# A fused decoder trunk: the first modulation quarter in two eighths, and input projection groups visited by single weight pieces

## The chip, the cores and the metric

The kernel runs on one core of a Trainium2 chip. The metric is the device time of one execution in microseconds. A core has TensorE (matmuls), VectorE, ScalarE, GpSimd and SyncE, each with its own instruction stream, joined by semaphores; DMA queues move data between HBM and the on-chip memory. Here SyncE issues all weight loads.

## The reference

Four residual layers on x (256 tokens x 2048), in f32:

```python
for layer in range(DEPTH):                       # DEPTH = 2
    mod = (silu(c) @ ada_w[layer] + ada_b[layer])    # 2048 -> 6 x 2048
    sh_m, sc_m, g_m, sh_f, sc_f, g_f = split(mod, 6)
    h = rmsnorm(x, norm_mix[layer]) * (1 + sc_m) + sh_m
    mix = attn_sgu_mixer(h, ...) if layer == 0 else short_conv_mixer(h, ...)
    x = x + g_m * mix
    h = rmsnorm(x, norm_ffn[layer]) * (1 + sc_f) + sh_f
    x = x + g_f * swiglu(h, ...)                 # D_FF = 5632
return rmsnorm(x, final_norm)
```

The first mixer projects h with w_in (2048 x 5632: 11 column groups of 512 for q, k, v, u, vg), runs 12 heads of dilated attention and 4 spatial gating groups, and projects back with w_out.

## The kernel before, in words

**Pieces and units.** Each f32 weight matrix is read in pieces of 256 rows x 512 columns (0.5 MB). SyncE loads a piece into one of 8 slots of `raw`. ScalarE makes its rounded high part (`hi_piece`, `whi`, 6 slots, L595), VectorE the low part (`lo_piece`, `wlo`, L965). TensorE then does three matmuls for each 128 rows and each half of the tokens (t = 0, 1): high x high, high x low, low x high. Two pieces make a unit, 24 matmuls of 512 columns. Units are numbered through the kernel: 0 to 43 the input projection, 44 to 59 the output projection, from `U_F0` = 60 the first FFN, then the convolution layer and the second FFN. SyncE, ScalarE and VectorE each run over the same unit numbers, ahead of TensorE: at unit u they load, split and subtract pieces 2u+4 and 2u+5.

**Visits.** A group of 512 output columns is accumulated in one of two pairs of PSUM banks, in turn. In the input projection the quarters k of the contraction become ready one after the other, so all 11 groups are first visited with k = 0 alone, eight of them then once for each k. A visit ends with an eviction of its bank into `kept` or `vtok` (`evict`, L623). A later visit of the same group is seeded: ScalarE writes the kept sums back into the bank before it begins (`seed`, L629). `keep_visit(v, t)` does the eviction of visit v and the seed of visit v + 2. TensorE's `begin` waits for the seed, or for the eviction of visit v - 2.

**Modulation.** `ADA` lists blocks of 1024 columns of ada_w. For each of them, 16 rows of tiles come through 6 slots (`ADA_SLOTS`); VectorE multiplies one by its column of silu(c) and adds it to `acc` (L989 the first, L993 the others); TensorE adds up the partitions with `reduce_cols` (L1475), VectorE adds the bias (`keep_cols`, L1011) and forms the gain (`quarter_gain`, L1035). The first four blocks hold 512 columns of shift and the same 512 of scale, a quarter q each. A load waits for the sum of the row six before it (`summed(sp, a - ADA_SLOTS)`). How many rows are loaded and summed by unit u is a hand-written table, `ADA_PACE`. SyncE's queue is in order: at unit u it issues the two pieces and then that unit's rows. VectorE's loop does `lo_next(n, 0)`, `lo_next(n, 1)`, then bookkeeping, then `ada_ops(n)`.

**The first norm.** x is squared and summed on ScalarE (L635), scaled (`norm_xn`, L656), turned by TensorE (`norm_turn`, L1512), scaled and shifted (`norm_scaled`, L669, 128 columns each), and split into high and low (L680, L690, L1055). `norm_front` does the first two blocks of 128 features of a quarter, `norm_back` the other two. Quarters 1 to 3 are reduced after units 9, 17 and 25 (`REDUCE_AT`). `idle_work` keeps TensorE busy before data is there.

**Start of the first FFN.** `last_units` and the first FFN units run by halves of the tokens, while `norm_first` does the residual and the norm. In `feed`, VectorE's sums of units 58 and 59 come at unit 60: `ada_ops(u0 - 2)`, `ada_ops(u0 - 1)`.

Of the kernel before, what the change touches and what calls it, by code (L numbers as in the profile page):

```python
# [14 lines left out]
P = 128  # L15
# [59 lines left out]
GROUP_UNITS = ([len(ks) for c, ks in VISITS] + 4 * [4] + len(F_UNITS) * [1] + (12 - 2 * F_VISITED) * [4] + 4 * [6]  # L75
# [5 lines left out]
GROUP_END = [sum(GROUP_UNITS[:g + 1]) - 1 for g in range(len(GROUP_UNITS))]  # L81
# [8 lines left out]
CLOSING = {2 * u + 1: g for g, u in enumerate(GROUP_END)}  # L90
# [36 lines left out]
QUARTER_OF = {j: (k, q) for k, w in ((0, SH_M), (1, SH_F)) for q in range(4) for j in (ADA.index((0, w, q)),)}  # L127
# [31 lines left out]
def norm_gain(k, q):  # L159
    return 8 + 2 * (k - 2) + q // 2 + 1 if k > 1 else 4 * k + q + 1  # L160
# [3 lines left out]
ADA_PACE = ((-1, KT), (8, 32), (16, 48), (24, 64), (33, 80), (42, 93), (50, 108), (U_F0 - 1, 124), (U_F0 + 19, 160), (U_F0 + 42, 192), (U_CI - 3, 284), (U_CI + 3, 286), (U_F1 - 3, 362), (U_F1 + 3, 364), (U_F1 + 24, 384), (U_END, 384))  # L164
# [98 lines left out]
def decoder_kernel(nc, x_in, c_col, pos, ada_w, ada_b, g_mix, g_ffn, w_in, sgu_w, sgu_b, w_out,  # L263
                   conv_in, conv_w, conv_out, ff_gate, ff_up, ff_down, g_fin, freq_in, ident_in,
                   mask_in, out):
    with ExitStack() as ctx:
# [127 lines left out]
        def scaled(engine, k, i, blocks=4):  # L394

            if (k, i) in SHARED:
                engine.wait_ge(hf_ve, 2 * SHARED.index((k, i)) + 2)
                if blocks == 4:
                    engine.wait_ge(hf_ready, BY_SA[k, i])
            else:  # L400
                engine.wait_ge(hf_ready, BY_SA[k, i] - 4 + blocks)
# [9 lines left out]
        def columns_of(v, j):  # L411

            layer, which, n = ADA[j]
            return v[:, :].rearrange("p (w f) -> p w f", f=KT)[:, which:which + 2, 4 * n:4 * n + 4]
# [61 lines left out]
        def weight_pieces():  # L476

            for v, c, k in IN_UNITS:
                for half in range(2):
                    yield piece_of(w_in_v, 2 * k + half, c)  # L480
# [17 lines left out]
        def _(sp):  # L498
# [7 lines left out]
            def load_ada(a):  # L506
# [83 lines left out]
        def _(sa):  # L590
# [85 lines left out]
            def norm_front(k, i, layer, sh):  # L676
# [4 lines left out]
                norm_back(k, i, layer, sh)  # L681
# [16 lines left out]
            def norm_quarter(q):  # L698
                for i in (2 * q, 2 * q + 1):
# [3 lines left out]
                    else:  # L703
                        norm_front(0, i, 0, SH_M)
# [1091 lines left out]
```

## Time and profile before

| | |
|---|---|
| median of 3 runs | 2269.42 us (2267.86 to 2270.99) |
| profiled execution, its own time | 2269.65 us |
| span of the profile | 2267.9 us |
| TensorE busy | 2228.1 us, 98% |
| VectorE, ScalarE, GpSimd busy | 72%, 51%, 5% |
| HBM traffic over the span | 271 GB/s |

Times in the trace count from the start of the span. A row of the timeline gives start, duration, engine, source line, operation and tiles; in square brackets stands how long the engine was idle before it and what ended that. Matmul durations overlap, so the spacing of starts is what a matmul costs. The granted clock of TensorE is 1.00 at 2.4 GHz and 0.50 at 1.2 GHz.

### The profile page before, as it was taken

What the parts mean: (1) busy time and instruction counts of PE and PEld (TensorE: products, weight loads), DVE (VectorE), ACT (ScalarE), POOL (GpSimd) and SP (SyncE); (2) the same over time, 40 slices, a digit from 0 to 9 for tenths busy, and PEclk for the clock granted to TensorE, in tenths of its full rate; (3) what the DMA queues carried; (4) which work ended last, traced back from release to release, by engine and by line L of the source; (5) the groups of instructions that cost most, each with busy time, mean ns of one, the idle gap of its engine ahead of it and who ended that gap; (6) DMA issues with size and microseconds to landing.
All of it is one profiled execution on the core that took longest, in us unless ns stands there. A gap on an engine that the chain in (4) does not pass through costs nothing.

```text
span 2267.9 us, 26801 instructions
## 1 busy us (share of the span) xinstructions
PE 2228.1 (98%) x10131; PEld 1845.2 (81%) x10131; DVE 1624.9 (72%) x1644; ACT 1153.6 (51%) x1541; POOL 102.6 (5%) x71
## 2 busy tenths in 40 slices
PE   5999999999999999999999999999999999999998
PEld 3888888788888888888888888888888888888887
DVE  6888889788987767677778878887664454445455
ACT  4688775577644344444464444446444433344443
POOL 0003201000000100000100000010000010000010
PEclk9999999999999999999999999999999999999999
DMA  9999879899888888888878898888876666666664
GB/s 345 362 365 351 272 268 330 304 344 330 308 311 281 293 290 292 285 286 285 285 243 304 300 313 301 307 281 270 271 229 187 189 192 194 195 185 195 187 192 142
DMA packets 286033, 615.91 MB, mean 272 GB/s; under 512 B 19792, under 2 KB 20176, under 8 KB 285520
## 3 DMA queue, kind: packets, MB, share of 16 engines
q1 hardware_dynamic: 284464, 613.50, 81.0%
q8 instruction: 81, 1.33, 0.2%
q10 hardware_dynamic: 1440, 0.69, 0.1%
q14 instruction: 48, 0.39, 0.1%
HBM read 612.02 MB, written 2.10 MB: 271 GB/s over the span
## 4 chain that ended last, share of the span: by engine, by line
PE 97%; DVE 1%; DMA 1%; issue 0%; ACT 0%; ACTq 0%; SPq 0%; DVEq 0%
PE ps L1420 31%; PE ps L1422 31%; PE ps L1421 31%; PE ps L1512 3%; DVE acc L993 1%; DMA ada<-ada_w 1%; PE ps L1475 1%; PE ps L1653 0%; PE ps L1602 0%; PE ps L1490 0%; PE ps L1491 0%; PE ps L1652 0%; PE ps L1604 0%; DVE hf L1073 0%; PE ps L1672 0%
## 5 line engine op out<-in xcount | busy, mean ns | idle before, releaser
L965 DVE TENSOR_TENSOR wlo<-raw,whi 128x1024 fp32r<-128x1024 f32 x776 | 938.3, 1235 | 293.6 <-ACT whi L595 292.0
L595 ACT ACTIVATE whi<-raw 128x1024 fp32r<-128x1024 f32 x776 | 805.3, 1058 | 614.7 <-PE ps L1422 425.0
L1420 PE MATMUL ps<-whi,h 128*128 128x512 f32 x2144 | 843.4, 393 | 5.4 <-DVE wlo L965 2.7
L1422 PE MATMUL ps<-whi,h 128*128 128x512 f32 x2144 | 836.6, 390 | 0.0
L1421 PE MATMUL ps<-wlo,h 128*128 128x512 f32 x2144 | 836.4, 390 | 0.0
L993 DVE SCALAR_TENSOR_TENSOR acc<-ada,cact,acc 128x1024 f32<-128x1024 f32 x368 | 482.3, 1311 | 20.8 <-DMA ada<-ada_w 8.4
L1420 PEld LDWEIGHTS ps<-whi,h 128*128 128x128 f32 x2144 | 403.4, 188 | 91.6 <-issue 8.0
L1422 PEld LDWEIGHTS ps<-whi,h 128*128 128x128 f32 x2144 | 403.4, 188 | 85.2
L1421 PEld LDWEIGHTS ps<-wlo,h 128*128 128x128 f32 x2144 | 403.7, 188 | 82.3
L1420 PE MATMUL ps<-whi,act 128*128 128x512 f32 x704 | 274.7, 390 | 0.0
L1422 PE MATMUL ps<-whi,act 128*128 128x512 f32 x704 | 274.0, 389 | 0.0
L1421 PE MATMUL ps<-wlo,act 128*128 128x512 f32 x704 | 273.9, 389 | 0.0
L568 POOL TENSOR_TENSOR x<-x,tmp 128x512 f32<-128x512 f32 x40 | 70.0, 1752 | 1912.5 <-DVE tmp L1128 1912.4
L1422 PEld LDWEIGHTS ps<-whi,act 128*128 128x128 f32 x704 | 132.2, 188 | 27.4
L1421 PEld LDWEIGHTS ps<-wlo,act 128*128 128x128 f32 x704 | 132.2, 188 | 27.3
L1420 PEld LDWEIGHTS ps<-whi,act 128*128 128x128 f32 x704 | 132.2, 188 | 27.2
L1420 PE MATMUL ps<-whi,mixed 128*128 128x512 f32 x256 | 100.8, 394 | 0.0
L1422 PE MATMUL ps<-whi,mixed 128*128 128x512 f32 x256 | 99.8, 390 | 0.0
L1421 PE MATMUL ps<-wlo,mixed 128*128 128x512 f32 x256 | 99.7, 389 | 0.0
L1128 DVE TENSOR_TENSOR tmp<-ps,grow 128x512 f32<-128x512 f32 x48 | 33.0, 690 | 89.3 <-PE ps L1422 89.3
L1168 DVE TENSOR_TENSOR prod<-ps,silu 128x512 f32<-128x512 f32 x44 | 29.9, 689 | 80.8 <-PE ps L1422 80.8
L623 ACT ACTIVATE silu<-ps 128x512 f32<-128x512 f32 x44 | 26.2, 599 | 108.7 <-PE ps L1422 108.7
(136 smaller groups left out, 983.2 us busy)
## 6 DMA issues: line engine op xcount, KB each, us to landing
ada<-ada_w SPq DMA_DIRECT2D x384, 512.0 KB, 6.7
raw<-ff_gate SPq DMA_DIRECT2D x176, 512.0 KB, 4.7
raw<-ff_up SPq DMA_DIRECT2D x176, 512.0 KB, 4.6
raw<-ff_down SPq DMA_DIRECT2D x176, 512.0 KB, 4.6
raw<-conv_in SPq DMA_DIRECT2D x96, 512.0 KB, 4.8
raw<-w_in SPq DMA_DIRECT2D x88, 512.0 KB, 5.8
raw<-w_out SPq DMA_DIRECT2D x32, 512.0 KB, 6.1
raw<-conv_out SPq DMA_DIRECT2D x32, 512.0 KB, 6.0
```

The costliest lines, as they stand in the source:

```text
L568: nc.gpsimd.tensor_tensor(xs, xs, tmp[:, r % 2, :], ALU.add).then_inc(x_pool, 1)
L595: nc.scalar.activation(whi[v % HIGH][:, :, :], raw[:, v % RAW], ACT.Copy).then_inc(hi_ready, 1)
L623: nc.scalar.activation(dst, ps[:, acc_bank(g, t), :], func).then_inc(acc_free[acc_bank(g, t)], 1)
L965: nc.vector.tensor_tensor(wlo[:, v % RAW], raw[:, v % RAW], whi[v % HIGH][:, :, :].bitcast(F32), ALU.subtract).then_inc(lo_ready, 1)
L993: nc.vector.scalar_tensor_tensor(out=to, in0=src, scalar=c, in1=to, op0=ALU.mult, op1=ALU.add)\
L1128: nc.vector.tensor_tensor(tmp[:, r % 2, :], ps[:, acc_bank(g, t), :], grow[:, COLS * n:COLS * n + COLS], ALU.mult).then_inc(acc_free[acc_b ...
L1168: nc.vector.tensor_tensor(prod[:, t, :], ps[:, acc_bank(g, t), :], silu[:, t, :], ALU.mult).then_inc(acc_free[acc_bank(g, t)], 1)
L1420: nc.tensor.matmul(to, high, whi[v % HIGH][:, k, :], start=begin, stop=False, skip_group_check=on)
L1421: nc.tensor.matmul(to, high, wlo[:, v % RAW, k, :], start=False, stop=False, skip_group_check=on)
L1422: ins = nc.tensor.matmul(to, low, whi[v % HIGH][:, k, :], start=False, stop=end, skip_group_check=on)
L1475: ins = nc.tensor.matmul(ps[:, ADA_BANK, COLS - 8 + n:COLS - 7 + n], sums[:, P * n:P * n + P], ones_r[:, 0:1].bitcast(F32), start=True, st ...
L1512: return nc.tensor.transpose(to, src, ident[:, :])
```

## The change

- The first quarter of the first modulation becomes two eighths (`ADA` entries -2 and -1): 256 columns of shift and of scale each, 16 rows of 0.25 MB each. `first_block`, `blocks_of` and `ada_cols` give their place and size. There are now 25 blocks and 400 rows instead of 24 and 384; `ADA_PACE` is rewritten to that.
- x is loaded behind three rows of the first eighth, not behind six rows of the first quarter.
- The first eighth feeds `norm_front` of both halves of the tokens, then the projection starts. The second eighth is loaded at units 0 and 1, reduced after unit 2 (`EIGHTH_AT`), and feeds `norm_back`.
- Eight groups are visited with piece 0 alone (units 0 to 3), then again with piece 1 alone (units 4 to 7), seeded. The other three are visited with both. So there are 46 visits instead of 38, the order of the bytes read changes, their number doesn't.
- ScalarE's loop handles two visits that end in one unit; TensorE's loop handles a piece as a visit of its own in units 0 to 7.
- Around the first FFN: the pace is 139 rows by unit 57, 140 by 61, 144 by 63, and `ada_ops` of units 58 and 59 move into `norm_first`.
- `idle_work` is placed anew.

The diff, cut to its core:

```diff
-VISITS = ([(c, (0,)) for c in IN_ORDER]
-          + [(c, (k,)) for k in (1, 2, 3) for c in IN_ORDER[:EARLY]]
-          + [(c, (1, 2, 3)) for c in IN_ORDER[EARLY:]])
-IN_UNITS = [(v, c, k) for v, (c, ks) in enumerate(VISITS) for k in ks]
-LAST = {c: v for v, (c, ks) in enumerate(VISITS)}
-UNIT_OF = {v: max(u for u, x in enumerate(IN_UNITS) if x[0] == v) for v in range(len(VISITS))}
-VISIT_AT = {u: v for v, u in UNIT_OF.items()}
-BEFORE = {v: w for v, (c, ks) in enumerate(VISITS) for w in range(v) if VISITS[w][0] == c}
-
-SEEDED = [v for v in BEFORE if len(VISITS[v][1]) == 1]
+FIRST_PART = IN_ORDER[:EARLY]
+
+VISITS = ([(c, (p,)) for p in (0, 1) for c in FIRST_PART] + [(c, (0, 1)) for c in IN_ORDER[EARLY:]]
+          + [(c, (2 * k, 2 * k + 1)) for k in (1, 2, 3) for c in IN_ORDER[:EARLY]]
+          + [(c, tuple(range(2, 8))) for c in IN_ORDER[EARLY:]])
+IN_PIECES = [(v, c, p) for v, (c, ps) in enumerate(VISITS) for p in ps]
+LAST = {c: v for v, (c, ps) in enumerate(VISITS)}
+LAST_PIECE = {v: max(i for i, x in enumerate(IN_PIECES) if x[0] == v) for v in range(len(VISITS))}
+UNIT_OF = {v: i // 2 for v, i in LAST_PIECE.items()}
+VISITS_AT = {u: [v for v in range(len(VISITS)) if UNIT_OF[v] == u] for u in range(U_OUT)}
+BEFORE = {v: w for v, (c, ps) in enumerate(VISITS) for w in range(v) if VISITS[w][0] == c}
+
+SEEDED = [v for v in BEFORE if len(VISITS[v][1]) <= 2]
 KEPT = {c: n for n, c in enumerate((0, 3, 1, 4, 2, 5, 9, 10))}
-FIRST_OF = {k: min(u for u, x in enumerate(IN_UNITS) if x[2] == k) for k in range(4)}
+FIRST_OF = {k: min(i for i, x in enumerate(IN_PIECES) if x[2] == 2 * k) // 2 for k in range(4)}
+SECOND_PART = EARLY
...
-ADA = ([(0, SH_M, q) for q in range(4)] + [(0, G_M, n) for n in range(2)]
+ADA = ([(0, SH_M, -2), (0, SH_M, -1)] + [(0, SH_M, q) for q in range(1, 4)] + [(0, G_M, n) for n in range(2)]
-QUARTERS = 4
+QUARTERS = 5
+QUARTER_OF = {j: (w == SH_F, max(n, 0)) for j, (l, w, n) in enumerate(ADA) if l == 0 and w in (SH_M, SH_F)}
+EIGHTH_AT = 2
...
+def blocks_of(j):
+
+    return 2 if j < 2 else 4
+
+
+def first_block(j):
+
+    return 2 * j if j < 2 else 4 * QUARTER_OF[j][1]
+
+
+def ada_cols(j):
+    return 2 * P * blocks_of(j) if j in QUARTER_OF else ADA_COLS
...
-ADA_PACE = ((-1, KT), (8, 32), (16, 48), (24, 64), (33, 80), (42, 93), (50, 108), (U_F0 - 1, 124), (U_F0 + 19, 160), (U_F0 + 42, 192), (U_CI - 3, 284), (U_CI + 3, 286), (U_F1 - 3, 362), (U_F1 + 3, 364), (U_F1 + 24, 384), (U_END, 384))
+ADA_PACE = ((-1, KT), (0, 24), (1, 32), (8, 48), (16, 64), (24, 80), (33, 96), (42, 109), (50, 126), (U_F0 - 3, 139), (U_F0 + 1, 140), (U_F0 + 3, 144), (U_F0 + 19, 176), (U_F0 + 42, 208), (U_CI - 3, 300), (U_CI + 3, 302), (U_F1 - 3, 378), (U_F1 + 3, 380), (U_F1 + 24, 400), (U_END, 400))
+BY_SA[0, 0], BY_SA[0, 1] = 6, 8
...
-            for a in range(ADA_SLOTS):
+            for a in range(3):
                 load_ada(a)
             sp.dma_start(x[:, :, :], x_in.rearrange("(t p) d -> p t d", p=P)).then_inc(x_loaded, 16)
-            for a in range(ADA_SLOTS, KT):
+            for a in range(3, KT):
...
+                if k == 0 and q == 0:
+                    sa.wait_ge(gsc_ready, blocks[0] // 2 + 1)
+                else:
+                    sa.wait_ge(gsc_ready, norm_gain(k, q))
+                    sa.wait_ge(mod_done, norm_mod(k, layer, sh, q))
...
+            norm_front(0, 0, 0, SH_M)
+            norm_front(0, 1, 0, SH_M)
             hi_piece(1)
-            norm_quarter(0)
             hi_piece(2)
             hi_piece(3)
 
 
             for n in range(U_SG + 2):
-                v = VISIT_AT.get(n)
+                visits = VISITS_AT.get(n, ())
                 hi_next(n, 0)
                 for t in range(2):
-                    if v is not None:
-                        keep_visit(v, t)
-                    if t == 0:
+                    if visits:
+                        keep_visit(visits[0], t)
+                    if t == 0 and len(visits) < 2:
                         hi_next(n, 1)
+                if len(visits) == 2:
+                    hi_next(n, 1)
+                    keep_visit(visits[1], 0)
+                    keep_visit(visits[1], 1)
+                if n == EIGHTH_AT:
+                    norm_quarter(0)
...
+                ada_ops(u - 2)
+                ada_ops(u - 1)
...
-                            if f == 0 and u + n == u0:
-                                ada_ops(u0 - 2)
-                                ada_ops(u0 - 1)
...
-                if VISIT_AT.get(n) in BEFORE and VISIT_AT[n] not in SEEDED:
-                    add_visit(VISIT_AT[n])
+                for v in VISITS_AT.get(n, ()):
+                    if v in BEFORE and v not in SEEDED:
+                        add_visit(v)
                 lo_next(n, 1)
                 if n == ANGLES_AT:
                     angles()
+                if n == EIGHTH_AT:
+                    keep_cols(1)
+                    quarter_gain(1)
+                    norm_back(0, 0)
+                    norm_back(0, 1)
                 if n in REDUCE_AT:
-                    keep_cols(REDUCE_AT[n])
-                    quarter_gain(REDUCE_AT[n])
+                    keep_cols(REDUCE_AT[n] + 1)
+                    quarter_gain(REDUCE_AT[n] + 1)
...
-            for k in range(7, 11):
+            for k in range(5, 13, 2):
                 summed(pe, OPS.index((0, k)))
                 idle_work(3)
             norm_turn(0, 0)
-            for k in range(12, 15):
-                summed(pe, OPS.index((0, k)))
-                idle_work(3)
+            norm_turn(0, 1)
+            summed(pe, OPS.index((0, 14)))
+            idle_work(1)
             reduce_cols(0)
-            norm_turn(0, 1)
-            idle_work(2)
+            idle_work(5)
 
 
             for n in range(U_SG + 2):
-                if n < 44:
-                    v, c, k = IN_UNITS[n]
-                    ks = VISITS[v][1]
-                    unit(n, v, ks.index(k), len(ks), h, (h_ready if k else front_ready) if n == FIRST_OF[k] else None,
+                if n < EARLY:
+                    for half in range(2):
+                        v, c, p = IN_PIECES[2 * n + half]
+                        for t in range(2):
+                            begin(v, t)
+                            if v == 0:
+                                pe.wait_ge(front_ready, t + 1)
+                            if v == SECOND_PART:
+                                pe.wait_ge(h_ready, t + 1)
+                            piece(2 * n + half, v, t, v not in SEEDED, True, h, 2 * p)
+                elif n < U_OUT:
+                    v, c, p = IN_PIECES[2 * n]
+                    parts, k = VISITS[v][1], p // 2
+                    unit(n, v, parts.index(p) // 2, len(parts) // 2, h, h_ready if k and n == FIRST_OF[k] else None,
                          lambda t: 2 * k + t + 1, 4 * k)
                 else:
                     out_unit(n - 44)
+                if n == EIGHTH_AT:
+                    reduce_cols(1)
                 if n in REDUCE_AT:
                     norm_turn(0, 2 * REDUCE_AT[n])
                     norm_turn(0, 2 * REDUCE_AT[n] + 1)
-                    reduce_cols(REDUCE_AT[n])
+                    reduce_cols(REDUCE_AT[n] + 1)
```

## Rows read from the trace of the kernel before

**Rows 1.** The page, busy us of each engine with its share and instructions.

```profile
PE 2228.1 (98%) x10131; PEld 1845.2 (81%) x10131; DVE 1624.9 (72%) x1644; ACT 1153.6 (51%) x1541; POOL 102.6 (5%) x71
```

**Rows 2.** Waits of TensorE: us in total, times, longest.

```profile
PE ps L1497 <- DVE acc L993: 24.2, 1, 24.2
PE ps L1420 <- DVE wlo L965: 2.7, 1, 2.7
```

**Rows 3.** Timeline of the start, ScalarE and VectorE.

```profile
19.44 0.63 ACT L635 ACTIVATE junk<-x 128x512 bf16<-128x512 f32 x1 [16.47 <-DMA x<-x_in]
...
21.01 8.51 DVE L993 SCALAR_TENSOR_TENSOR acc<-ada,cact,acc 128x1024 f32<-128x1024 f32 x6 [6.39 <-DMA ada<-ada_w]
...
30.22 5.45 DVE L993 SCALAR_TENSOR_TENSOR acc<-ada,cact,acc 128x1024 f32<-128x1024 f32 x4
```

**Rows 4.** Timeline of TensorE, column sums, first matmul, turns after unit 9.

```profile
35.82 1.92 PE L1475 MATMUL ps<-ones_r,acc 128*128 128x1 f32 x16 [0.35 <-DVE acc L993]
...
40.05 0.79 PE L1420 MATMUL ps<-whi,h 128*128 128x512 f32 x1 [0.99 <-DVE h L1055]
...
96.86 1.03 PE L1512 MATMUL ps<-ident,xn 128*128 128x128 f32 x8
```

**Rows 5.** Timeline of SyncE, VectorE and TensorE at the first FFN.

```profile
410.29 13.82 SPq L518 DMA_DIRECT2D ada<-ada_w  x2
424.16 0.98 SPq L504 DMA_DIRECT2D raw<-ff_gate  x2
...
422.44 6.84 DVE L993 SCALAR_TENSOR_TENSOR acc<-ada,cact,acc 128x1024 f32<-128x1024 f32 x5
...
430.56 0.67 PE L1420 MATMUL ps<-whi,h 128*128 128x512 f32 x1 [2.72 <-DVE wlo L965]
...
434.28 0.39 PE L1420 MATMUL ps<-whi,h 128*128 128x512 f32 x1
```

**Rows 6.** Timeline of ScalarE, evictions one unit apart.

```profile
64.42 0.60 ACT L623 ACTIVATE kept<-ps 128x512 f32<-128x512 f32 x1 [1.17 <-PE ps L1422]
...
69.86 0.60 ACT L623 ACTIVATE kept<-ps 128x512 f32<-128x512 f32 x1 [1.17 <-PE ps L1422]
```

**Rows 7.** Windows: us, busy us of PE, PEld, DVE, ACT, POOL, clock, DMA share, GB/s.

```profile
86.00:96.00 10.00, 10.00 (x46) 8.29 (x45) 8.75 (x8) 6.21 (x9) 0.00 (x0) 1.00 1.05 387
```

**Rows 8.** Groups by form on VectorE: busy us, mean ns; 512 columns.

```profile
L1388 DVE SCALAR_TENSOR_TENSOR final<-x,rstd,gfin 128x512 f32<-128x512 f32 x2 | 1.5, 748 | 0.0
```

**Rows 9.** DMA queues at 10:20 and at 20:27: packets, MB, share of 16 engines.

```profile
q10 hardware_dynamic: 920, 0.57, 18.5%
...
q1 hardware_dynamic: 1404, 2.71, 105.5%
```

**Rows 10.** Tile raw, 1800 to 2200 us, 0.5 MB each, issue to landing.

```profile
DMA to landing us min/median/max: 3.4/4.4/5.1
```

**Rows 11.** Timeline of ScalarE, first norm.

```profile
39.45 0.79 ACT L669 ACTIVATE hf<-ps,mod,gsc 128x128 f32<-128x128 f32 x2
...
40.59 0.79 ACT L669 ACTIVATE hf<-ps,mod,gsc 128x128 f32<-128x128 f32 x2
...
42.88 1.32 ACT L656 ACTIVATE xn<-x,rstd 128x512 f32<-128x512 f32 x2
```

**Rows 12.** Timeline of ScalarE in seeded visits, without idle time.

```profile
107.58 1.04 ACT L595 ACTIVATE whi<-raw 128x1024 fp32r<-128x1024 f32 x1
108.53 0.58 ACT L623 ACTIVATE kept<-ps 128x512 f32<-128x512 f32 x1
109.20 0.60 ACT L629 ACTIVATE ps<-kept 128x512 f32<-128x512 f32 x1
109.74 1.05 ACT L595 ACTIVATE whi<-raw 128x1024 fp32r<-128x1024 f32 x1
```

**Rows 13.** Timeline of ScalarE, table load and sines.

```profile
75.92 1.28 ACT L851 ACT_TABLE_LOAD   x1
...
77.70 1.04 ACT L595 ACTIVATE whi<-raw 128x1024 fp32r<-128x1024 f32 x1
```

More of the change, by code:

```diff
@@ L74 @@
 F_UNITS = [(k, c, w) for k in range(4) for c in range(F_VISITED) for w in range(2)]
-GROUP_UNITS = ([len(ks) for c, ks in VISITS] + 4 * [4] + len(F_UNITS) * [1] + (12 - 2 * F_VISITED) * [4] + 4 * [6]
+GROUP_UNITS = (4 * [4] + len(F_UNITS) * [1] + (12 - 2 * F_VISITED) * [4] + 4 * [6]
                + 10 * [4] + 4 * [5] + 16 * [4] + 12 * [4] + 4 * [6] + 10 * [4] + 4 * [5])
@@ L80 @@
 G_CO, G_F1 = G_CI + 12, G_CI + 16
-GROUP_END = [sum(GROUP_UNITS[:g + 1]) - 1 for g in range(len(GROUP_UNITS))]
+GROUP_END = [UNIT_OF[v] for v in range(G_OUT)] + [U_OUT + sum(GROUP_UNITS[:g + 1]) - 1 for g in range(len(GROUP_UNITS))]
 OUT_UNITS = ([(n, k) for k in (0, 1, 3, 2) for n in range(2)]
@@ L88 @@
 GROUP_END[G_CI], GROUP_END[G_F1] = U_CI + 6, U_F1 + 6
-CLOSING = {2 * u + 1: g for g, u in enumerate(GROUP_END)}
+CLOSING = {LAST_PIECE.get(g, 2 * u + 1): g for g, u in enumerate(GROUP_END)}
 USED_TO = [0]
@@ L400, in scaled @@
             else:
-                engine.wait_ge(hf_ready, BY_SA[k, i] - 4 + blocks)
+                engine.wait_ge(hf_ready, BY_SA[k, i] if blocks == 4 else 2 * i + 2)
         def hf_of(k, i, m0, m1):
@@ L411, in columns_of @@
         def columns_of(v, j):
-            layer, which, n = ADA[j]
-            return v[:, :].rearrange("p (w f) -> p w f", f=KT)[:, which:which + 2, 4 * n:4 * n + 4]
+            which, f = ADA[j][1], first_block(j)
+            return v[:, :].rearrange("p (w f) -> p w f", f=KT)[:, which:which + 2, f:f + blocks_of(j)]
         def half_columns(v, j, n):
@@ L476, in weight_pieces @@
         def weight_pieces():
-            for v, c, k in IN_UNITS:
-                for half in range(2):
-                    yield piece_of(w_in_v, 2 * k + half, c)
+            for v, c, p in IN_PIECES:
+                yield piece_of(w_in_v, p, c)
             for n, k in OUT_UNITS:
@@ L512, in load_ada @@
                 if j in QUARTER_OF:
-                    to = to.rearrange("p (w n) -> p w n", w=2)
-                    src = w.rearrange("p (w n) -> p w n", w=6)[:, which:which + 2, COLS * n:COLS * n + COLS]
+                    to = to[:, 0:ada_cols(j)].rearrange("p (w n) -> p w n", w=2)
+                    at = P * first_block(j)
+                    src = w.rearrange("p (w n) -> p w n", w=6)[:, which:which + 2, at:at + P * blocks_of(j)]
                 else:
@@ L703, in norm_quarter @@
                     else:
-                        norm_front(0, i, 0, SH_M)
+                        norm_back(0, i, 0, SH_M)
                 for i in (2 * q + 3, 2 * q + 4):
@@ L1031, in quarter_gain @@
             def quarter_gain(j):
-                k, q = QUARTER_OF[j]
-                col = mod_column(0, ADA[j][1] + 1, 4 * q)
+                k, f, m = QUARTER_OF[j][0], first_block(j), blocks_of(j)
+                col = mod_column(0, ADA[j][1] + 1, f)
                 ve.wait_ge(mod_done, cols_done(*ADA[j]))
-                nc.vector.scalar_tensor_tensor(out=gsc[:, 4 * q:4 * q + 4], in0=mod[:, col:col + 4], scalar=1.0,
-                                               in1=gain[:, 2 * k, 4 * q:4 * q + 4], op0=ALU.add, op1=ALU.mult)\
+                nc.vector.scalar_tensor_tensor(out=gsc[:, f:f + m], in0=mod[:, col:col + m], scalar=1.0,
+                                               in1=gain[:, 2 * k, f:f + m], op0=ALU.add, op1=ALU.mult)\
                     .then_inc(gsc_ready, 1)
@@ L1084, in norm_front, with norm_back @@
                 low_part(k, i, 0, 2)
+                if k:
+                    norm_back(k, i)
+            def norm_back(k, i):
                 ve.wait_ge(h_hi, 8 * k + i + 1)
@@ L1243, in _ @@
             norm_front(0, 0, 0, SH_M)
+            norm_front(0, 1, 0, SH_M)
             lo_piece(1)
-            norm_front(0, 1, 0, SH_M)
             lo_piece(2)
@@ L1408, in half_unit, with piece @@
             def half_unit(u, g, t, first, last, of, k0, half):
-                v = 2 * u + half
+                piece(2 * u + half, g, t, first and half == 0, last and half == 1, of, k0 + 2 * half)
+            def piece(v, g, t, first, last, of, k0):
                 on = g in SEEDED
@@ L1415, in half_unit @@
                 for k in range(2):
-                    high = of[:, k0 + 2 * half + k, P * t:P * t + P]
-                    low = of[:, k0 + 2 * half + k, S + P * t:S + P * t + P]
-                    begin = first and half == 0 and k == 0
-                    end = last and half == 1 and k == 1
+                    high = of[:, k0 + k, P * t:P * t + P]
+                    low = of[:, k0 + k, S + P * t:S + P * t + P]
+                    begin = first and k == 0
+                    end = last and k == 1
                     nc.tensor.matmul(to, high, whi[v % HIGH][:, k, :], start=begin, stop=False, skip_group_check=on)
@@ L1422, in half_unit @@
                     ins = nc.tensor.matmul(to, low, whi[v % HIGH][:, k, :], start=False, stop=end, skip_group_check=on)
-                if last and half == 1:
+                if last:
                     ins.then_inc(acc_done[t], 1)
@@ L1473, in reduce_cols @@
                 sums = ready_sums(j, 0)
-                for n in range(8):
-                    ins = nc.tensor.matmul(ps[:, ADA_BANK, COLS - 8 + n:COLS - 7 + n], sums[:, P * n:P * n + P],
+                last = 2 * blocks_of(j)
+                for n in range(last):
+                    at = COLS - last + n
+                    ins = nc.tensor.matmul(ps[:, ADA_BANK, at:at + 1], sums[:, P * n:P * n + P],
                                            ones_r[:, 0:1].bitcast(F32), start=True, stop=True)
```

10 lines of the change are left out of this document (3 added, 7 removed).

## The prediction

> **What bounds the kernel now.** I read the page first: TensorE is busy for 98% of the span [rows 1]. So a gain must come from stretches in which it does not run, or runs slowly. Its list of waits shows where these are: 24.2 us before the first matmul, and 2.7 us behind one weight piece [rows 2]. The second thing to read is what the first real matmul at 40.05 us waited for. VectorE sums 16 rows of the modulation; x lands at 19.44 us between the sixth and the seventh row, the seventh starts at 21.01 us, and the last ends at 30.22 + 5.45 = 35.67 us [rows 3]. From there 4.38 us lead to the first matmul, of which 1.92 us are the column sums on TensorE [rows 4]. The third thing is the place of the 2.7 us wait. It is the start of the first FFN: SyncE's queue sat for 13.82 us on two modulation loads, the weight pieces behind them were issued only at 424.16 us, and VectorE freed the slots with five sums from 422.44 us on. TensorE idles 2.72 us before 430.56 us and then issues nine matmuls in 3.72 us [rows 5]. In steady work a unit (24 matmuls) takes 69.86 - 64.42 = 5.44 us, 0.227 us a matmul, with ScalarE idle for 1.17 us in each half [rows 6]. DMA runs at 387 GB/s where it is wanted [rows 7].
>
> **Part 1, the earlier start.** Before x, 3 x 0.25 MB are queued instead of 6 x 0.5 MB: 2.36 MB less, 6.1 us at the rate of [rows 7]; x lands at about 13.3 us. After it come 13 sums of half size. Their duration stands in the trace for 512 columns: 748 ns [rows 8]. The gap between dependent sums is (5.45 - 1.28)/3 - 1.28 = 0.11 us [rows 3], so one takes 0.86 us. The loads' rows are now 1 KB. A packet of some 0.6 KB took 0.185 x 160/920 = 32 ns, one of 1.9 KB 1.055 x 112/1404 = 84 ns [rows 9]; 1 KB lies at about 48 ns, 16 packets an engine make 0.77 us a load. VectorE stays the slower of the two. Last sum: 13.3 + 0.77 + 12 x 0.86 + 0.75 + 0.78 (mean and reciprocal, 29.44 to 30.22 us) = 25.9 us. Then 4.38 us less half of 1.92 us: the first matmul at 29.3 us, 10.75 us earlier. The first piece is in time: it is issued behind the last row, at about 20 us, and pieces took 4.4 us to land in quiet stretches [rows 10].
>
> Of the size of DMAs the Trainium skill (DMA: Bandwidth & Descriptors, section Bandwidth) says to batch them to 1 MiB or more; its table gives 6.15 us for 1 MB and 0.95 us for 64 KB, which as an estimate makes 2.0 us for one of 256 KB. Taken one after another that would be 32 us for an eighth and would leave nothing of the gain; but loads of 512 KB at 387 GB/s land 1.35 us apart in this trace, overlapped, so I keep the rows.
>
> **Part 2, what the start hands on.** I count from the new first matmul, T. Before, ten units end at 96.86 us [rows 4], 56.8 us after the start; unit 8 begins at 45.9 us. The changed kernel:
> - The first 12 matmuls are slow, 0.43 us each: piece 0 ends at T + 5.1. ScalarE evicts it (0.6), splits piece 5 (0.95), VectorE its low part (1.15): T + 8.0. Only then come sums 16 to 23: 0.4 + 7 x 0.86 = 6.4 us, until T + 14.4.
> - There are still six slots. Load 22 waits for sum 16 (T + 8.4), load 23 for sum 17; pieces 6 and 7 stand behind them and go out at T + 9.8 and T + 10.4. Landing takes 4.4 us: T + 14.2 and T + 15.5. ScalarE's split of piece 6 comes ahead of the eviction of visit 2, whose bank visit 4 wants: TensorE stalls for 2 us. Split 7 ends at T + 17.4, its low part at T + 18.5, and sums 24 to 31 at T + 24.9. TensorE wants them at about T + 21.
> - Load 31 waits for sum 25, so pieces 8 and 9 go out at T + 20.3 and land at T + 24.7 and T + 26.0. Split, two evictions (1.2), split, low part: T + 29.0. Behind it on VectorE stands keep_cols(1), and the gain is there at T + 29.4.
> - ScalarE then does two norm_back, 40.59 - 39.45 = 1.14 us each, and two xn, 1.3 us [rows 11]: T + 33.0. Only now can it seed visit 8.
> - In units 3 to 6 each piece is a visit of its own: ScalarE has a split, two evictions and two seeds for every 2.72 us of TensorE. In the trace these take 0.95, 0.67 and 0.54 us from start to start [rows 12]: 0.95 + 2 x 1.21 = 3.37 us a visit. Eight visits: 27.0 us against TensorE's 21.8. In unit 5 the table load and the sines stand in between, 77.70 - 75.92 = 1.8 us [rows 13], which were hidden before. With 1.4 us for the last half visit unit 8 begins at T + 33.0 + 27.0 + 1.8 + 1.4 = T + 63.2.
> That is 17.3 us more than 45.9 against 10.75 us won: unit 8 begins 6.5 us later than before. VectorE's sums of the next quarter follow the late splits and hold up the reduction after unit 9 by some 0.4 us. The extra reduction on TensorE (0.84 us warm) lies under the wait for the seeds. From there on pace and work per unit are the old ones, and ScalarE's idle time takes up the rest: loss 6.9 us. The unknowns: landing. Its bounds are 3.4 and 5.1 us [rows 10], a half load possibly 0.65 us below; since three such landings stand in the chain, -3 and +2 us. T itself: the constants' 0.69 MB share the way of x, +-1 us.
>
> **Part 3, the first FFN.** The pace now puts row 139 at unit 57, one more row by unit 61 and four by 63, and the sums of the boundary stand in norm_first. No load there waits for a late sum, so the pieces go out as slots of raw come free. The 2.72 us go, and of the nine slow matmuls 3.72 - 9 x 0.227 = 1.7 us: gain 4.4 us. The cost is about three more sums (4.2 us of VectorE) in units 42 to 57, spread over its idle time. If that cover is gone, the residual before the FFN is late by up to 1.4 us; at nothing in the sum.
>
> **Sum.** +6.9 - 4.4 = +2.5 us. The profiled execution took 2269.65 us by its own time, 1.75 us over its span and 0.23 us above the median; so the forecast is 2272.0 us. What this measurement can tell from no change is about 0.2%, 4.5 us: no measurable change, with two larger effects in it that cancel.
>
> **Rivals.** (a) The forecast, 2272.0 us, own range 2268 to 2276, chance 0.46.
> (b) Faster: the chain of slots doesn't bind. If the second eighth is summed when unit 2 ends (T + 18.9), the gain is there at T + 20.2, seeds begin 9.2 us earlier, and the time is 2262.8 us. For it: DMA has the bytes of the eighth by then at 387 GB/s. Against it: six slots, and pieces queued behind loads that wait. It decides when the second gain comes before T + 22.5. Chance 0.20.
> (c) ScalarE isn't the limit either (a seed or an eviction overlaps the next one): all of the start and the FFN's gap are won, 2269.65 - 10.75 - 4.4 = 2254.5 us. [rows 12] speak against it. Chance 0.04.
> (d) Slower: TensorE's clock falls in the new waits. After 2.7 us of idling nine matmuls went at 0.43 us, half speed [rows 5]; here two or three waits of 2 to 4 us lie close together and then 19% of idling in every visit. Where two such stretches aren't covered by seeds they cost 1.7 us each, and with slow landings 2 us more: 2277 us. It decides if visits 8 to 10 run at the lower clock. Chance 0.18. The Trainium skill (TensorE: Matmul & The Clock Gate, section HAM oscillation) tells of kernels that pay this after every wait; whether waits this short do it here no row shows.
> (e) The FFN's gap stays, since VectorE is fuller before it: 2276.4 us, chance 0.12. Against it: 13.82 us of blocked queue is what the new pace takes away.
>
> **How the numbers follow.** Faster by over 0.2%: (b) and (c), 0.24. Slower by over 0.2%: (d), most of (e) and the upper tail of (a), 0.31. The rest is 0.45. The range goes from (b) to (d), 2263 to 2277.5 us, and leaves out (c) and slower mixtures.
>
> **What would show it.** First matmul at 28.3 to 30.3 us. Piece 6 issued behind a load that waits for a sum. A wait of 2 to 5 us before the second column sum, then one for ScalarE's seed. Splits of ScalarE 3.4 us apart from about 63 to 92 us with no idle time. The reduction after unit 9 some 7 us later than 97.7 us. After the first FFN's start no queue wait of 13.82 us and TensorE level with before plus 2 to 3 us. The prediction is wrong if TensorE doesn't wait in visits 8 to 15, or if the gap at 427 us is still there.

## The result: 8.0 us slower

The changed kernel takes 2277.6 us (median of 6 runs, 2275.91 to 2278.94), the kernel before 2269.56 us (6 runs, 2267.86 to 2270.99). The ratio is 1.0036, 95% interval 1.0025 to 1.0046. The forecast was 2272.0 us with a range up to 2277.5 us; the time lies just above it, and "no measurable change" did not hold: the kernel is slower, clear of the interval. The profiled execution is the fastest of the six, 2275.91 us with a span of 2274.2 us, so the trace shows 6.3 of the 8.0 us.

TensorE's waits in the changed kernel (waited for: us in total, times, longest), which answer to [rows 2]:

```profile
PE ps L1540 <- DMA sgub<-sgu_b: 18.6, 1, 18.6
PE ps L1461 <- ACT ps L649: 5.0, 8, 2.2
PE ps L1461 <- ACT vtok L643: 4.4, 1, 4.4
PE ps L1518 <- issue: 2.1, 1, 2.1
...
PE ps L1461 <- ACT kept L643: 2.0, 1, 2.0
```

The wait behind a weight piece is gone from the list. In its place stand waits for ScalarE: eight for a seed (L649), one for the eviction of visit 2 (vtok), one for that of visit 4 (kept). Where they lie on TensorE's timeline:

```profile
31.49 0.51 PE L1461 MATMUL ps<-whi,h 128*128 128x512 f32 x1 [1.06 <-DVE h L1084]
...
47.27 0.50 PE L1461 MATMUL ps<-whi,h 128*128 128x512 f32 x1 [4.43 <-ACT vtok L643]
...
56.66 1.02 PE L1518 MATMUL ps<-ones_r,acc 128*128 128x1 f32 x8 [2.05 <-issue]
59.67 0.79 PE L1461 MATMUL ps<-whi,h 128*128 128x512 f32 x1 [1.99 <-ACT kept L643]
...
68.47 0.50 PE L1461 MATMUL ps<-whi,h 128*128 128x512 f32 x1 [0.66 <-ACT ps L649]
...
90.54 0.50 PE L1461 MATMUL ps<-whi,h 128*128 128x512 f32 x1 [2.22 <-ACT ps L649]
...
107.70 1.04 PE L1555 MATMUL ps<-ident,xn 128*128 128x128 f32 x8
```

Read against [rows 4]: the first matmul comes 8.56 us earlier, but the turns after unit 9 come 10.84 us later. In between TensorE has the matmuls of the same ten units; the only thing more is the column sum of the second eighth, eight short matmuls that the kernel before did ahead of its first one. ScalarE has eight visits more to evict and to seed. Visits follow each other every 3.37 us, where TensorE needs 2.72. The rest of the distance is in ScalarE's and SyncE's timelines:

```profile
26.28 14.46 SPq L538 DMA_DIRECT2D ada<-ada_w  x8
40.79 0.98 SPq L523 DMA_DIRECT2D raw<-w_in  x2
41.81 10.01 SPq L538 DMA_DIRECT2D ada<-ada_w  x8
51.87 0.98 SPq L523 DMA_DIRECT2D raw<-w_in  x2
```

The two pieces at 40.79 us are 6 and 7, those at 51.87 us are 8 and 9. For 14.46 us and 10.01 us the queue is taken by eight quarter-megabyte rows, which wait for sums. ScalarE meanwhile:

```profile
45.67 1.06 ACT L615 ACTIVATE whi<-raw 128x1024 fp32r<-128x1024 f32 x1 [6.87 <-DMA raw<-w_in]
46.63 1.07 ACT L643 ACTIVATE vtok<-ps 128x512 f32<-128x512 f32 x2
...
58.07 1.06 ACT L615 ACTIVATE whi<-raw 128x1024 fp32r<-128x1024 f32 x1 [8.45 <-DMA raw<-w_in]
...
66.21 1.04 ACT L615 ACTIVATE whi<-raw 128x1024 fp32r<-128x1024 f32 x1
67.15 0.58 ACT L643 ACTIVATE kept<-ps 128x512 f32<-128x512 f32 x1
67.82 0.60 ACT L649 ACTIVATE ps<-kept 128x512 f32<-128x512 f32 x1
...
69.57 1.05 ACT L615 ACTIVATE whi<-raw 128x1024 fp32r<-128x1024 f32 x1
...
86.48 1.28 ACT L880 ACT_TABLE_LOAD   x1
...
88.27 1.04 ACT L615 ACTIVATE whi<-raw 128x1024 fp32r<-128x1024 f32 x1
```

It is idle for 6.87 and 8.45 us because a piece has not landed, with the eviction that TensorE wants right behind; from 66.21 us on it has no idle time, and one visit (a split, two evictions, two seeds) takes it 69.57 - 66.21 = 3.36 us. VectorE's sums of the second eighth:

```profile
39.00 0.48 DVE L1018 TENSOR_SCALAR acc<-ada,cact 128x512 f32<-128x512 f32 x1
...
49.82 6.74 DVE L1022 SCALAR_TENSOR_TENSOR acc<-ada,cact,acc 128x512 f32<-128x512 f32 x8
...
62.41 0.16 DVE L1064 SCALAR_TENSOR_TENSOR gsc<-mod,gain 128x2 f32<-128x2 f32 x1
```

At the first FFN the picture is the other way. SyncE's queue in the changed kernel, to be read against [rows 5], has no row held up there for a sum for more than 0.9 us (the weight loads wait for slots that TensorE frees, as in steady work), and TensorE has no wait over 0.3 us:

```profile
416.12 1.73 SPq L523 DMA_DIRECT2D raw<-ff_gate  x2
...
421.08 0.47 SPq L538 DMA_DIRECT2D ada<-ada_w  x1
```

The first turns of the convolution layer's norm, the same work in both kernels, before and after:

```profile
1184.83 1.03 PE L1512 MATMUL ps<-ident,xn 128*128 128x128 f32 x8
```

```profile
1191.12 1.03 PE L1555 MATMUL ps<-ident,xn 128*128 128x128 f32 x8
```

The changed kernel is 10.84 us behind after unit 9 and 6.29 us behind here: the first FFN gives back 4.55 us, and from there to the end the distance stays.

### The profile page after: what moved, and what is told of

It is laid out like the page before. It is cut to its first block, busy times and chain, and to the rows that moved or that the text cites. A ratio compares the mean times of both kernels' runs of the same rounds, so it can differ in the third digit from the quotient of the medians.

```text
span 2274.2 us, 26896 instructions
## 1 busy us (share of the span) xinstructions
PE 2229.4 (98%) x10126; PEld 1842.8 (81%) x10126; DVE 1628.9 (72%) x1662; ACT 1169.8 (51%) x1573; POOL 102.6 (5%) x71
## 4 chain that ended last, share of the span: by engine, by line
PE 96%; ACT 2%; DMA 1%; DVE 1%; issue 0%; SPq 0%; ACTq 0%; DVEq 0%
PE ps L1461 31%; PE ps L1463 30%; PE ps L1462 30%; PE ps L1555 2%; DMA ada<-ada_w 1%; ACT whi L615 1%; PE ps L1518 1%; DMA raw<-w_in 0%; DVE acc L1022 0%; ACT kept L643 0%; ACT ps L649 0%; PE ps L1707 0%; PE ps L1645 0%; PE ps L1533 0%; PE ps L1534 0%
## 5 line engine op out<-in xcount | busy, mean ns | idle before, releaser
L1461 PE MATMUL ps<-whi,h 128*128 128x512 f32 x2144 | 844.5, 394 | 14.2 <-ACT ps L649 5.0
L1022 DVE SCALAR_TENSOR_TENSOR acc<-ada,cact,acc 128x1024 f32<-128x1024 f32 (+1 forms) x383 | 486.8, 1271 | 23.9 <-DMA ada<-ada_w 9.9
```

Source lines behind the costliest of these rows:

```text
L1022: nc.vector.scalar_tensor_tensor(out=to, in0=src, scalar=c, in1=to, op0=ALU.mult, op1=ALU.add)\
L1461: nc.tensor.matmul(to, high, whi[v % HIGH][:, k, :], start=begin, stop=False, skip_group_check=on)
```

## The experiments

Each time is a median beside runs of the kernel before on the same chip; these have medians of 2269.74, 2270.00 and 2269.86 us in the three sets. The changed kernel was timed only beside the 2269.56 us of the result, and its six runs spread over 3.0 us. So a difference of one or two microseconds between medians is little by itself, and the traces have to carry it.

For that the traces have a good mark: TensorE's turns after unit 9. From there to the end (own time of the profiled execution, less the start of these turns) the changed kernel takes 2275.91 - 107.70 = 2168.2 us, and seven of the experiments take 2168.2 to 2168.4 us. With the old pace at the first FFN it is 2172.8 us (before) and 2172.7 us (the start alone). Three experiments lie elsewhere, and each of them has one more wait at the reduction after unit 9. So what an execution gains or loses by its start can be read at the turns.

**The pace at the first FFN alone**, put on the kernel before:

```diff
-(42, 93), (50, 108), (U_F0 - 1, 124), (U_F0 + 19, 160)
+(42, 93), (50, 110), (U_F0 - 3, 123), (U_F0 + 1, 124), (U_F0 + 3, 128), (U_F0 + 19, 160)
...
                 norm_front(1, 1, 0, SH_F)          # in norm_first
+                ada_ops(u - 2)
+                ada_ops(u - 1)
```

> The kernel before with only the new pace around the first FFN (the same bytes at the same units as in the changed kernel, ada_ops of units 58 and 59 in norm_first). Theory A, a queue blocked behind a load that waits for a late sum makes the gap: no wait of 13.8 us in SyncE's queue, the 2.7 us wait and the nine slow matmuls are gone, 4.4 us faster, about 2265.2 us. Rival B, the gap comes from the token-wise units or from slots of raw: it stays, 2269.6 us.

Measured: 2265.49 us, ratio 0.9982 (0.9973 to 0.9991), 4.25 us faster. SyncE's queue at that place:

```profile
410.67 0.47 SPq L518 DMA_DIRECT2D ada<-ada_w  x1
418.74 1.73 SPq L504 DMA_DIRECT2D raw<-ff_gate  x2
```

The 13.82 us of [rows 5] have become 0.47 us. Theory A holds, and this kernel beats both. The two edits, the pace and the place of `ada_ops`, were made together; what each of them gives is not shown.

**The start alone**: the changed kernel with the old pace and place of `ada_ops` at the first FFN.

```diff
-(50, 126), (U_F0 - 3, 139), (U_F0 + 1, 140), (U_F0 + 3, 144), (U_F0 + 19, 176)
+(50, 124), (U_F0 - 1, 140), (U_F0 + 19, 176)
```

> The changed kernel with the old pace and the old place of ada_ops around the first FFN. Theory A, start and FFN are independent: the gap of 2.7 us and the slow matmuls come back, 4.3 us slower, 2281.9 us, 12 us over the kernel before. Rival B, the later arrival at the FFN closes the gap by itself: 2277.6 us.

Measured: 2282.20 us, ratio 1.0057 (1.0044 to 1.0071). The gap is back, as a wait and as its cause in the queue:

```profile
PE ps L1462 <- DVE wlo L994: 2.7, 1, 2.7
```

```profile
422.75 13.87 SPq L538 DMA_DIRECT2D ada<-ada_w  x2
```

So the two halves of the change are independent: +12.3 us from the start, -4.6 us (2277.6 - 2282.2) from the pace, beside 4.25 us when the pace was put on the kernel before.

Up to unit 42 this kernel is the changed kernel, so its trace is a second look at the same start. Its turns after unit 9 come at 109.31 us, 1.61 us later than in the changed kernel's trace. Piece 6, issued at 40.23 us, took 6.2 us to land instead of 4.9 us, and after the 2.21 us wait for the sines the clock fell:

```profile
46.42 1.06 ACT L615 ACTIVATE whi<-raw 128x1024 fp32r<-128x1024 f32 x1 [8.17 <-DMA raw<-w_in]
```

```profile
91.30 0.79 PE L1462 MATMUL ps<-whi,h 128*128 128x512 f32 x1 [2.21 <-ACT ps L649]
91.89 0.63 PE L1463 MATMUL ps<-wlo,h 128*128 128x512 f32 x1
```

From that wait to the turns it takes 18.01 us, in the changed kernel 17.16 us. The late piece accounts for about 0.75 of the 1.61 us, the clock for 0.85.

**Sines late.**

```diff
-ANGLES_AT, TRIG_AT = 3, 5
+ANGLES_AT, TRIG_AT = 3, 8
```

> The changed kernel with the table load and the sines at unit 8 instead of 5. Theory A, ScalarE sets the time of visits 8 to 15: 1.8 us less, about 2275.8 us, no seed wait over 1 us among the last visits. Rival B, weight pieces or VectorE's sums bind there anyway: 2277.6 us.

Measured: 2276.08 us, 1.5 us less than the changed kernel; the 2.2 us wait is gone, and no seed wait is over 0.4 us. Theory A: table load and sines take 1.8 us on the chain of ScalarE. The traces must be compared with care here: the turns come at 108.01 us, 1.3 us before those of the start alone, but 0.3 us after those of the changed kernel's own trace, since pieces 6 and 8 took 6.0 and 6.6 us to land.

**Pieces 6 and 7 first.**

```diff
-            for v in range(4):
+            for v in range(8):
                 load_piece(v)
...
-                    if v < PIECES:
+                    if 8 <= v < PIECES:
```

> The changed kernel with pieces 6 and 7 issued ahead of the rows of the second eighth. Theory A, what counts is when the last sum of the second eighth is there, and VectorE makes those: the 4.4 us wait before visit 4 goes, but most of it comes back before the column sum; sum 31 moves from 25.1 to about 23 us after the first matmul, 2 us faster, 2275.6 us. Rival B, the wait before visit 4 and its slow matmuls are lost for good: 6 us faster, 2271.6 us.

Measured: 2275.01 us, 2.6 us less. TensorE's waits in the first hundred microseconds:

```profile
PE ps L1518 <- issue: 6.8, 1, 6.8
PE ps L1461 <- ACT ps L649: 4.9, 7, 2.2
```

The 4.4 us and 2.0 us waits for evictions are gone, and the wait for the column sum has grown from 2.1 to 6.8 us. A wait removed from TensorE was mostly paid again at the next place: theory A.

**Twelve half slots** for the rows of the two eighths. A quarter-megabyte row fills half of a slot of `ada`; here the other half is used as well.

```diff
+        def ada_slot(a):
+            if a < EIGHTHS:                      # 2 * KT rows of 0.25 MB
+                n = a % (2 * ADA_SLOTS)
+                return ada[:, n // 2, COLS * (n % 2):COLS * (n % 2) + COLS], half_loaded[n], a // (2 * ADA_SLOTS) + 1
...
-                if a >= ADA_SLOTS:
-                    summed(sp, a - ADA_SLOTS)
+                if slot_user(a) >= 0:            # a - 12 for the eighths
+                    summed(sp, slot_user(a))
```

> The changed kernel with twelve half slots for the rows of the two eighths, in the same memory. Theory A, the six slots block SyncE's queue, and pieces 8 and 9 land late for that: the second gain comes about 24.4 instead of 31 us after the first matmul, which itself is 1 us earlier; about 8 us faster, 2269.7 us. Rival B, VectorE's sums alone set it: 2 us faster, 2275.6 us.

Measured: 2271.41 us, 6.2 us less. The same places:

```profile
42.57 0.98 SPq L542 DMA_DIRECT2D raw<-w_in  x2
...
48.16 6.74 DVE L1042 SCALAR_TENSOR_TENSOR acc<-ada,cact,acc 128x512 f32<-128x512 f32 x8
54.81 2.35 DVE L1013 TENSOR_TENSOR wlo<-raw,whi 128x1024 fp32r<-128x1024 f32 x2
...
57.27 0.16 DVE L1084 SCALAR_TENSOR_TENSOR gsc<-mod,gain 128x2 f32<-128x2 f32 x1
```

Pieces 8 and 9 are issued 9.3 us earlier, and the second gain comes at 57.27 instead of 62.41 us, 25.7 us after the first matmul where theory A had 24.4. The last sum itself moved by only 54.9 - 56.56 = -1.7 us. Most of the gain is thus the low parts of pieces 8 and 9, which VectorE now does back to back in front of the gain. The first matmul didn't move (31.56 us), against theory A in that point. TensorE still waits 6.1 us for the column sum, since VectorE's sums of the second eighth end only at 48.16 + 6.74 = 54.9 us: that series of sums is what is left.

**Evict first.**

```diff
-                hi_next(n, 0)
-                keep_visit(visits[0], 0) ... keep_visit(visits[0], 1)
-                hi_next(n, 1)
-                keep_visit(visits[1], 0) ... keep_visit(visits[1], 1)
+                for half in range(2):
+                    keep_visit(visits[half], 0)
+                    keep_visit(visits[half], 1)
+                    hi_next(n, half)
```

> The changed kernel with ScalarE's order in units 0 to 3 turned round: evictions of a visit, then the split. Theory A, TensorE's waits in visits 4 and 6 are not on the path; the path is VectorE's sums, the second gain, ScalarE's seeds: the 4.4 us and 2.0 us waits go, the wait for the column sum grows by about as much, and split 5 is 0.7 us later; no gain, about 2278 us. Rival B, each wait of TensorE counts: 4 to 6 us faster, about 2272.5 us.

Measured: 2282.01 us, 4.4 us more. Theory B is out, and A, which had no loss, missed the price. Now a split stands behind an eviction that waits for TensorE, and VectorE's sums stand behind that split: its low part of piece 5 starts at 40.76 us, that of piece 7 at 52.22 us, and the last eight sums run from 53.36 us, 3.5 us later than in the changed kernel. But of this only 0.95 us are left at the turns after unit 9 (108.65 us). The larger part comes behind them: VectorE's sums of the next quarter end only at 109.33 + 2.67 = 112.0 us, TensorE waits 2.41 us for them, and eight matmuls then run at half speed. From the turns to the end this execution takes 4.3 us more than the changed kernel's:

```profile
112.10 1.92 PE L1520 MATMUL ps<-ones_r,acc 128*128 128x1 f32 x16 [2.41 <-issue]
```

**VectorE adds instead of seeds.**

```diff
-SEEDED = [v for v in BEFORE if len(VISITS[v][1]) <= 2]
+SEEDED = [v for v in BEFORE if len(VISITS[v][1]) == 2]
```

> The changed kernel with visits 8 to 15 not seeded by ScalarE but added to kept by VectorE afterwards. Theory A, VectorE then has 2.3 us of low parts, 2.6 us of additions and 2.8 us or more of sums for each unit of 5.44 us and becomes the bound: about 3 us slower, 2281 us. Rival B, ScalarE's seeds were the only limit of these units: 5 us faster, 2272.6 us.

Measured: 2281.87 us, 4.3 us more. TensorE waits for VectorE's additions:

```profile
PE ps L1461 <- DVE kept L1242: 8.4, 3, 4.0
```

Theory A: ScalarE's load can't simply be handed over, since VectorE is nearly full too: from 66 to 100 us it is busy for 30.7 of 34 us here, and for 27.6 us in the changed kernel.

**Narrow seeds**: 16 seeds of visits 8 to 15 copy 32 of 512 columns. This leaves part of the sum out of the result.

```diff
-                nc.scalar.activation(ps[:, acc_bank(g, t), :], src, ACT.Copy).then_inc(seeded, 1)
+                w = 32 if g < 2 * EARLY else COLS
+                nc.scalar.activation(ps[:, acc_bank(g, t), 0:w], src[:, 0:w], ACT.Copy).then_inc(seeded, 1)
```

> The changed kernel with the 16 seeds of visits 8 to 15 copying 32 of 512 columns, so that the other columns' first parts are left out of the result. Theory A, ScalarE's work per visit sets visits 8 to 15: a seed is some 0.3 us shorter, a visit takes 2.8 instead of 3.37 us, 4.8 us faster, about 2272.8 us. Rival B, landing of the pieces or VectorE's low parts bind right behind: under 2 us faster, 2276 us or more.

Measured: 2274.20 us, 3.4 us less (the fastest of 11 runs 2270.68, the slowest 2276.47). ScalarE's rhythm:

```profile
67.96 1.04 ACT L615 ACTIVATE whi<-raw 128x1024 fp32r<-128x1024 f32 x1
...
69.57 0.20 ACT L650 ACTIVATE ps<-kept 128x32 f32<-128x32 f32 x1
...
70.52 1.04 ACT L615 ACTIVATE whi<-raw 128x1024 fp32r<-128x1024 f32 x1
```

A visit takes 70.52 - 67.96 = 2.56 us of ScalarE, less than TensorE's 2.72; the waits for seeds fall from 5.0 to 1.9 us. So ScalarE's work per visit is what sets these units, nearer to A than to B. About a microsecond of A's price is not there. In the trace it is a new wait: the column sum after unit 9 waits 0.71 us, and from the turns to the end it takes 2169.2 us, 1.0 us more than in the changed kernel.

**x behind six half rows.**

```diff
-            for a in range(3):
+            for a in range(6):
                 load_ada(a)
             sp.dma_start(x[:, :, :], ...)
-            for a in range(3, KT):
+            for a in range(6, KT):
```

> The changed kernel with x behind six half rows instead of three. Theory A, x's place hardly matters: x lands 2 us later, three sums fewer come after it, the first matmul stays within 1 us of 31.5 us; 2277.6 us. Rival B, the rows behind x are the bound of the start: 2 us faster, 2275.6 us.

Measured: 2276.46 us, 1.1 us less than with three. The start went as rival B said: the sums of three more rows are done while VectorE waits for x anyway, the last sum ends at 22.88 + 3.31 = 26.2 us instead of 28.0, and the first matmul comes at 29.69 us. Yet little of it is handed on. Piece 6, issued at 38.99 us, took 6.8 us to land, TensorE waited 6.34 us for the eviction, and the last eight sums start at 49.94 us, no earlier than in the changed kernel (49.82 us). The turns, at 106.21 us, are 1.5 us earlier, because this time piece 8 landed in 4.4 us:

```profile
52.19 0.98 SPq L523 DMA_DIRECT2D raw<-w_in  x2
```

```profile
56.58 1.06 ACT L615 ACTIVATE whi<-raw 128x1024 fp32r<-128x1024 f32 x1 [6.84 <-DMA raw<-w_in]
```

A difference of 1.1 us is within the scatter of the two kernels, so whether x is better behind three rows or behind six is not shown.

**Reduction after unit 3**, on top of twelve half slots and late sines.

```diff
-ANGLES_AT, TRIG_AT = 3, 5
-EIGHTH_AT = 2
+ANGLES_AT, TRIG_AT = 6, 8
+EIGHTH_AT = 3
```

> Twelve half slots, and besides the sines at unit 8, the angles at unit 6, and the second eighth reduced after unit 3 instead of 2. Theory A, ScalarE's chain from its first seed sets the time of units 4 to 7: it starts 3 us earlier, since it seeds while VectorE still sums, and has 1.8 us less in it; 2271.4 - 1.6 - 2.9 = 2266.9 us, 2.8 us faster than the kernel before. Rival B, the norm of the second eighth is now in the open before unit 4 and takes it back: 2269.8 us or more.

Measured: 2275.81 us, 4.4 us more than with twelve half slots alone. Rival B, and more than it gave:

```profile
67.88 0.76 PE L1481 MATMUL ps<-whi,h 128*128 128x512 f32 x1 [8.71 <-issue]
```

VectorE's last sum ends at 54.9 us as with twelve half slots alone, 3.3 us before TensorE's column sums start at 58.23 us, so the wait for the sum is gone. But the second gain comes only at 65.13 us, and ScalarE's norm starts at 66.08 us: TensorE stands still for 8.71 us before unit 4. At the turns after unit 9 this trace is only 0.8 us behind that of twelve half slots (103.35 and 102.53 us). The other 3.6 us come behind them, as with the evictions first: the column sum waits 1.73 us for VectorE's sums of the next quarter (106.11 us), and the matmuls behind it run slowly again.

**Three mends**: twelve half slots, sines at unit 8, x behind six half rows.

> The changed kernel with twelve half slots, sines at unit 8 and x behind six half rows. Theory A, the three gains lie in different stretches of one chain and add: 2277.6 - 6.2 - 1.5 - 1.1 = 2268.8 us, no measurable difference from the kernel before. Rival B, they overlap: 2271 us.

Measured: 2267.94 us, ratio to the kernel before 0.9992 (0.9984 to 1.0001), 9.7 us less than the changed kernel. The three gains add, 8.8 us by the single runs. But 4.25 us of advantage over the kernel before come from the pace at the FFN alone, so even the mended start still loses some 2 us against the old one. TensorE reaches the turns after unit 9 at 98.88 us, before it did so at 96.86 us [rows 4].

## Why the prediction was wrong

The mechanism was right in the main, and two terms of the sum were too small: the supply of rows behind x, and the landing of a weight piece. Of the 5.6 us between forecast and median they make 3.9 us in the trace; the other 1.7 us are the distance of the profiled execution from the median.

**Part 1, the first matmul: 31.49 us, forecast 29.3 with +-1.** The step that failed is "one takes 0.86 us ... VectorE stays the slower of the two". Behind x the rows didn't come every 0.77 us. The changed kernel's VectorE:

```profile
14.77 0.75 DVE L1022 SCALAR_TENSOR_TENSOR acc<-ada,cact,acc 128x512 f32<-128x512 f32 x1 [6.35 <-DMA ada<-ada_w]
15.69 0.75 DVE L1022 SCALAR_TENSOR_TENSOR acc<-ada,cact,acc 128x512 f32<-128x512 f32 x1 [0.17 <-DMA ada<-ada_w]
17.31 0.75 DVE L1022 SCALAR_TENSOR_TENSOR acc<-ada,cact,acc 128x512 f32<-128x512 f32 x1 [0.87 <-DMA ada<-ada_w]
18.69 5.29 DVE L1022 SCALAR_TENSOR_TENSOR acc<-ada,cact,acc 128x512 f32<-128x512 f32 x6 [0.63 <-DMA ada<-ada_w]
```

Three sums wait 0.17 to 0.87 us for their row, 1.7 us together; x itself landed by 13.92 us, 0.6 us late. The DMA was moving 359 GB/s from 10 to 20 us, 0.67 MB of it the constants, in 1163 small packets. Whether the constants held up the rows wasn't tried by itself and stays open. Twelve slots didn't help here, so it was not the slots.

**Part 2, what the start hands on.** From the first matmul, forecast and trace: sum 16 done at 8.4 and 39.48 - 31.49 = 8.0 us; piece 6 landed at 14.2 and 14.2; last sum of the second eighth at 24.9 and 25.1; piece 8 landed at 24.7 and 26.6; second gain at 29.4 and 31.1; ScalarE's next split at 33.0 and 34.7; unit 8 at 63.2 and 65.3. The term that failed is "land at T + 24.7". It has 4.4 us for a piece, the median of [rows 10], and piece 8 took 6.2 us (51.87 to 58.07 us), outside the forecast's own bounds of 3.4 and 5.1 us. The rows queued in front of it do not explain that. Of the eight, six had landed by 51.6 us, and from 50 to 52 us the DMA moved only 116 GB/s. In three traces with the same loads in this order up to small shifts, the changed kernel, the start alone and x behind six, piece 6 took 4.9, 6.2 and 6.8 us and piece 8 took 6.2, 6.2 and 4.4 us. So a landing here has a spread of 2 us, and what sets it in one execution stays open.

Two of the hits were luck. The forecast had the first twelve matmuls at half speed and the eviction after them at T + 5.1. They ran at full speed, and the eviction came at T + 4.3 because ScalarE did four splits first. And piece 6 went out 0.5 us earlier than forecast and landed 0.5 us more slowly. The rest stood: 3.37 us a visit and 1.79 us for the sines were met to 0.01 us; the last half visit took 1.8 us instead of 1.4. The 0.4 us at the reduction after unit 9 were not there. Sum of the errors: 2.2 + 2.1 - 0.4 = 3.9 us, 10.84 us lost instead of 6.9.

**Part 3, the first FFN: 4.55 us in the trace, forecast 4.4**, and 4.25 and 4.6 us in the two experiments that tried it. The fuller VectorE before it cost nothing that the traces show: from the turns after unit 9 to the end the pace alone and the changed kernel both take 2168.2 us.

**The rivals.** (b), the chain of slots doesn't bind, is refuted: with twice the slots 6.2 us came back. Slots alone don't bring its time either: the second gain then comes 25.7 us after the first matmul, (b) had 20.2, since VectorE's sums bind next. (c) is refuted by the narrow seeds. (d) was half right: the clock did fall. Windows of the changed kernel (us, busy us of the engines, granted clock, DMA share, GB/s):

```profile
47.00:52.00 5.00, 4.73 (x14) 3.73 (x15) 4.10 (x5) 2.62 (x5) 0.00 (x0) 0.66 0.83 263
...
59.00:65.00 6.00, 5.33 (x13) 4.21 (x14) 3.11 (x5) 5.29 (x13) 0.00 (x0) 0.51 1.05 390
65.00:95.00 30.00, 25.04 (x102) 18.13 (x101) 23.93 (x31) 28.51 (x49) 0.00 (x0) 1.00 1.01 364
```

The slow stretches lie in visits 4 and 6, both in front of a later wait (for the column sum, for the seed), and so cost nothing there. In visits 8 to 15, with mostly 0.35 us of idling in each 3.37 us, the clock stayed at full speed; so it did in visits 8 to 10 of the start alone and of the kernel with pieces 6 and 7 first. Its price does come up elsewhere: in the start alone and with pieces 6 and 7 first the clock fell after the 2.2 us wait for the sines, and cost 0.85 and 0.91 us. (e) is refuted.

**What stays open.** The profiled execution is 1.7 us faster than the median of its six. The others show a granted clock of 0.995 or 0.996 instead of 0.997. They have no trace. But the start alone, traced in an execution 0.2 us from its own median, has the same start and its turns 1.61 us later, and behind the turns the traces differ by no more than their waits. So the missing 1.7 us lie most likely before unit 9, in a later landing of a piece and in slow matmuls behind the wait for the sines. What decides on either in one execution isn't shown.

## What to carry to other kernels

When a start is made earlier, follow each in-order queue past the start: the rows that used to be loaded in the quiet before it now share slots, queue and VectorE with the steady work, and a load that waits for a slot holds back every load behind it (13.82 us at the first FFN [rows 5], 14.46 and 10.01 us here). A finer split of a contraction costs an eviction and a seed for each part more, and that is paid on ScalarE even when TensorE's work is the same. Take landing times from a stretch like the one that is forecast, and take their spread with them: here the same piece landed in 4.4 us in one trace and in 6.2 us in another. Look for a mark in the trace behind which all versions take the same time; what each start is worth can then be read off there. And try each half of a double change by itself: here one half alone is the best of the kernels, 4.25 us under the kernel before.

## What the hardware showed that was not expected

- A wait of 4.43 us of TensorE was followed by eight matmuls 0.43 us apart, one of 1.99 us behind the eight short column sums by eleven or so; six waits of about 0.35 us, 3.37 us apart, left the granted clock at 1.00. A wait of 2.2 us was followed by some eight slow matmuls in two traces and by none in the changed kernel's.
- The first matmuls after the start ran at full speed in the changed kernel's profile (the granted clock there was 1.00) where before they went at half speed until 44.9 us. In the kernels with evictions first, with sines late and with twelve half slots they started slow again (first matmuls of 0.79, 0.80 and 0.80 us) with the same idle work in front. So it is no gain of the change.
- Half-size rows on VectorE cost 0.86 us in series, against 1.39 us for full ones: two halves are a quarter dearer than one whole, and by these spacings 32 sums for the first quarter make about 27.5 us of VectorE instead of 22.2.
